# Attention of two layers: values four steps back, transposition two steps back, then scores

## The edit

The order of TensorE and of ScalarE within the steps of a pair is rewritten. On TensorE the scores of steps 0 to 3 are issued at the top of their iterations; from step 4 on an iteration holds values of j-4, turn of j-2, scores of j. On ScalarE an iteration holds the eviction of values j-4, the copy of the turned weights of j-2, the exponential of j, then the weight split of the next pair where there is one. The head of the next pair stands ahead of the last values. VectorE and GpSimd are unchanged.

```diff
@@ att_pe
-        for j in range(J + 3):
-            if j < J:
+        for j in range(J + 4):
+            if j < 4:
                 before(j)
                 scores(j)
-            if j == J + 1 and nxt:
+            if j == J + 3 and nxt:
                 head(nxt[0])
-            if j >= 3:
-                values(j - 3)
-            if 1 <= j <= J:
-                turn(j - 1)
+            if j >= 4:
+                values(j - 4)
+            if 2 <= j <= J + 1:
+                turn(j - 2)
+            if 4 <= j < J:
+                before(j)
+                scores(j)
@@ att_act
-        for j in range(J + 3):
-            if j == J + 2 and nxt:
+        for j in range(J + 4):
+            if j == J + 3 and nxt:
                 head(nxt[0])
-            if j >= 3:
-                out(j - 3)
+            if j >= 4:
+                out(j - 4)
+            if 2 <= j <= J + 1:
+                n = len(steps[j - 2][2]) * P
+                act.wait_ge(A["t"], i * J + (j + 1))
+                act.wait_ge(A["o"], i * J + (j - 1))
+                act.activation(pt[j % npt][0][:, 0:n], slot((j - 2) % 4, 0, n), ACT.Copy).then_inc(A["hi"], 1)
             if j < J:
...
-            if 1 <= j <= J:
-                n = len(steps[j - 1][2]) * P
-                act.wait_ge(A["t"], i * J + (j + 2))
-                act.wait_ge(A["o"], i * J + j)
-                act.activation(pt[(j - 1) % npt][0][:, 0:n], slot((j - 1) % 4, 0, n), ACT.Copy
-                               ).then_inc(A["hi"], 1)
```

## The program it belongs to

```python
s = einsum('bqhd,bkhd->bhqk', q, k) * scale      # layer 1: + bias, local keys and context keys
p = softmax(s, axis=-1)
o = einsum('bhqk,bkhd->bqhd', p, v)
```

## Baseline

| | |
|---|---|
| time, median of 3 runs | 2558.95 us (2555.55 to 2564.67) |
| time of the profiled execution | 2559.43 us |
| its span | 2557.6 us |
| TensorE busy | 2344.2 us (92%) |
| VectorE busy | 1431.1 us (56%) |
| ScalarE busy | 1218.1 us (48%) |
| GpSimd busy | 284.9 us (11%) |
| mean granted clock of TensorE, 226 to 530 us (layer 0 attention) | 0.88 |
| the same, 1380 to 1830 us (layer 1 attention) | 0.89 |

### Its profile

One profiled execution on the slowest core, in us unless ns is written; L12 is line 12 of the kernel. 1 busy time (PEld: TensorE's weight loads), 2 busy tenths in 40 slices (PEclk: granted clock), 3 DMA queues, 4 the chain that ended last, 5 costly groups with the idle time before them and its releaser, 6 DMA issues. The chain is left out here.

```text
span 2557.6 us, 32589 instructions
## 1 busy us (share of the span) xinstructions
PE 2344.2 (92%) x12520; PEld 1976.7 (77%) x12520; DVE 1431.1 (56%) x1973; ACT 1218.1 (48%) x1791; POOL 284.9 (11%) x225
## 2 busy tenths in 40 slices
PE   7987888889999999999998888888787999999997
PEld 2736777777699999989957778788676888888786
DVE  1245555554334443333344555545527999999897
ACT  2324445443243432323244444444336777777776
POOL 0002323331000000000002222222100000000000
PEclk9998888889999999999998988888888999999999
DMA  8052000003132432433241110012009999999997
GB/s 339 25 197 83 9 6 3 0 26 124 74 124 102 155 130 109 173 148 148 99 162 40 39 39 39 39 39 89 1 25 372 357 355 381 375 364 367 375 363 263
DMA packets 41431, 393.82 MB, mean 154 GB/s; under 512 B 5424, under 2 KB 5680, under 8 KB 11952
## 3 DMA queue, kind: packets, MB, share of 16 engines
q1 hardware_dynamic: 37696, 378.91, 38.2%
q0 software_dynamic: 3600, 13.11, 2.0%
HBM read 381.52 MB, written 11.53 MB: 154 GB/s over the span
## 5 line engine op out<-in xcount | busy, mean ns | idle before, releaser
L590 DVE TENSOR_TENSOR w_lo<-raw,w_hi 128x1024 fp32r<-128x1024 f32 (+1 forms) x181 | 211.0, 1171 | 364.1 <-ACT w_hi L585 364.1
L1964 DVE TENSOR_TENSOR w_lo<-raw,w_hi 128x1024 fp32r<-128x1024 f32 x302 | 362.2, 1222 | 27.7 <-ACT w_hi L1581 18.6
L585 ACT ACTIVATE w_hi<-raw 128x1024 fp32r<-128x1024 f32 (+2 forms) x202 | 200.5, 998 | 340.6 <-PE ps L402 325.0
L1581 ACT ACTIVATE w_hi<-raw 128x1024 fp32r<-128x1024 f32 x302 | 319.0, 1060 | 72.5 <-PE ps L402 54.3
L891 POOL TENSOR_TENSOR p<-p,rinv 128x768 f32<-128x768 f32 (+2 forms) x136 | 158.5, 1165 | 1256.9 <-DVE rinv L879 1256.9
L402 PE MATMUL ps<-xm_hi,w_hi 128*128 128x384 f32 x704 | 238.6, 339 | 0.3 <-issue 0.3
L402 PE MATMUL ps<-xm_hi,w_lo 128*128 128x384 f32 x704 | 235.4, 334 | 0.0
L402 PE MATMUL ps<-xm_lo,w_hi 128*128 128x384 f32 x704 | 235.3, 334 | 0.0
L402 PE MATMUL ps<-w_hi,xq_hi 128*128 128x512 f32 (+1 forms) x576 | 223.5, 388 | 1.4 <-DVE xq_lo L1956 1.4
L402 PE MATMUL ps<-w_hi,xq_lo 128*128 128x512 f32 (+1 forms) x576 | 215.8, 375 | 0.0
L402 PE MATMUL ps<-w_lo,xq_hi 128*128 128x512 f32 (+1 forms) x576 | 215.5, 374 | 0.0
(11 more groups left out here) (311 smaller groups left out, 5427.5 us busy)
## 6 DMA issues: line engine op xcount, KB each, us to landing
raw<-stream SPq DMA_DIRECT2D x168, 1536.0 KB, 8.5
raw_e<-stream SPq DMA_DIRECT2D x33, 1536.0 KB, 9.7
mod_e<-stream SPq DMA_DIRECT2D x15, 1536.0 KB, 10.2
mod_x<-stream SPq DMA_DIRECT2D x10, 1536.0 KB, 11.9
biasb<-bias SPq DMA_DIRECT2D x8, 896.0 KB, 4.5
res<-xT SPq DMA_DIRECT2D x1, 3072.0 KB, 10.6
raw<-fourier SPq DMA_DIRECT2D x2, 1536.0 KB, 13.4
raw<-stream SPq DMA_DIRECT2D x6, 512.0 KB, 3.6
```

What stands on the lines that cost most here:

```text
L585: act.activation(whi[r][:, 0:cols], src, ACT.Copy).then_inc(hi_ready[r], 1)
L590: dve.tensor_tensor(wlo[r][:, 0:cols], src, whi[r][:, 0:cols].bitcast(F32), ALU.subtract).then_inc(lo_ready[r], 1)
L1581: act.activation(ring_hi[r][:, :], raw_e[s][:, u % 3, :], ACT.Copy).then_inc(ring_hi_ready[r], 1)
L1964: dve.tensor_tensor(ring_lo[r][:, :], raw_e[s][:, u % 3, :], ring_hi[r][:, :].bitcast(F32), ALU.subtract).then_inc(ring_lo_ready[r], 1)
```

## On the chip

Slower: a run takes 1.6% more time than it did.

The changed kernel takes 2604.75 us (median of three runs, 2598.72 to 2604.81) against 2558.95 us: 1.0157 times the time before, 95% interval 1.0131 to 1.0183 (the quotient of the two medians alone is 1.0179). It is slower, by less than two per cent. The profiled execution has a span of 2596.9 us against 2557.6 us, 39.3 us more (one execution each, for the changed kernel the fastest of its three; the medians are 45.8 us apart).

What follows compares the result with a forecast made beforehand. The prediction took TensorE as the busiest engine in attention, with next scores waiting for ScalarE's eviction. It added 28 us for layer 1 and 4 us for layer 0: 2559 + 32 = 2591, given as 2590 us, range 2566 to 2618.

Steps and rivals of the forecast that it cites:

- the loop: Scores, maximum, exponential, eviction, next scores: in layer 1 the next scores could start 1.1 us later; 3.5 us for each pair.
- the clock: Named without a size and left out of the sum: more idle time could also bring more half clock.
- the gain at the start: Start of each pair: two score groups of 1 to 1.5 us run inside TensorE's wait for the first weights.
- The gain at the start is eaten: Layer 1, start of a pair: scores 4 come no earlier than before, so nothing of the gain is left there.
- the 41.4 us named for the first weights: TensorE's waits for the first weights of every pair, over eight pairs of layer 1, up to 4.9 us at once.
- The head of the next pair: Moves behind one more values on TensorE; in layer 0 nearly 0.9 us a pair was counted as gain.
- The other side: Evictions find slack, 1.5 us at the start of each of 14 pairs stays: 2538 us; chance of faster 0.13.

## Afterwards

### Why the prediction was right on the whole, and where two of its terms were off

The forecast was 2590 us, slower, in a range of 2566 to 2618; 2604.75 us was measured.

**The main cause.** The kernel is slower because ScalarE now evicts the values of step j-3 behind the exponential of step j, so that the scores of j+1, which need that PSUM slot, wait for an exponential that needs the scores of j. With this order of ScalarE alone the kernel took 2621 us, with TensorE's new order alone 2542 us, against 2559 before and 2605 with both. That is the step on which the forecast rested, and it held. In layer 1 the loop costs twice: by its own length, some 3.8 us for a pair (26.7 us in seven pairs are left when matmuls that nobody reads stand in its waits, at a mean granted clock of 0.92), and by the clock, 2.7 us more for a pair in the mean (those matmuls took 18.9 us off seven pairs, 8.8 of them off a single pair). The split between the two is an estimate.

**Layer 1, forecast 3.5 us a pair, 28 us in all; measured 6.5 and 52.** The loop was sized well, as far as that split goes: against its 3.8 us stand the forecast 3.5. The term that was mis-sized is the clock, which the sum left out and named only as a risk. In the kernel before, a pair of layer 1 runs at 0.50 for about twelve microseconds and then at full clock; in five of seven pairs of the changed kernel it was 0.50 for over twenty in all, in two of these because it fell a second time. Why full clock came back so late is not shown: in the pair of the table TensorE worked from 1630.87 to 1642.06 us without a wait and stayed at 0.50, and two other pairs of the same kernel, with the same order, were back at 1.00 more than ten microseconds sooner. The forecast followed the scores through a pair; counted from scores 0 in one pair of each trace (in the changed kernel one of 67.5 us):

| start of scores | before, us | after, us | later | forecast |
|---|---|---|---|---|
| 4 | 16.5 | 16.3 | -0.2 | 0 |
| 5 | 20.7 | 21.6 | 0.9 | 0.5 |
| 6 | 23.9 | 27.7 | 3.9 | 2.7 |
| 7 | 27.0 | 33.0 | 6.0 | 3.8 |

The direct waits for evictions in that pair were only 0.39 and 0.24 us: at half clock the matmuls themselves, nearly twice as long (15 matmuls of values in 3.29 us instead of 1.80), fill the loop. Who reads only the idle time (8 us of 45.6 in seven pairs) puts the loss elsewhere.

**Layer 0, forecast 0.7 us a pair slower, 4 us in all; measured 2.4 us faster, 14 in all.** The waits came in the steps forecast, but larger: 0.37, 1.27 and 1.27 us ahead of scores 7, 8 and 9 of a pair, 2.9 us, where 0.5 us in three or four steps was counted. They replaced others, and the sum of TensorE's waits in five pairs is 53 us before and after. Mis-sized was the gain at the start. The third group of scores fills part of the wait for the first weights (2.31 to 1.24 us), and from the first turn on TensorE is at full clock, where before the first turn and the scores behind it still ran slowly: that turn's six transpositions took 0.88 us instead of 1.54, the next scores 1.29 instead of 2.01. The values of step 0 start 9.5 us after scores 0 instead of 11.9. The forecast had 1.5 us for this, as long as a group of scores takes, without an earlier rise of the clock, and let 0.9 survive; 11.1 of the 11.8 us gained in five pairs are shorter matmuls, not shorter waits. TensorE's order alone brings 3.9 us for a pair here (309.3 against 328.6 us in five), and the loop takes 1.5 of them back. Single executions differ here by some 3 us: three later kernels with the same code in layer 0 took 313.7 to 314.0 us for the five pairs, where the changed kernel took 316.8. The forecast's own terms did not add up either: 1.5 to 2 us of waits against 1.8 us of gains is about nothing, and not the 0.7 us that it put on a pair.

**The two errors had opposite signs**: layer 1 24 us too little, layer 0 18 us too much, and that the total came nearer than its parts is luck.

**"The gain at the start is eaten" in layer 1** held: with TensorE's order alone, seven pairs took 428.9 us against 429.4. The second turn has to wait for its weights until 10.7 us after scores 0 in both kernels, because VectorE starts on step 1 no sooner (6.11 us after scores 0 in both). The gain was also read too large: the forecast let two groups of scores run inside the first wait, but only scores 2 stands ahead of the first turn; scores 3 stands ahead of the second. In one pair the first wait went from 4.85 to 3.96 us and the second from 0.61 to 1.64. And the 41.4 us named for the first weights are 24 waits, some three for a pair.

**The head of the next pair** moved behind one more values group to save nearly 0.9 us in layer 0; the wait behind it in five pairs fell from 4.7 to 2.4 us, 0.5 a pair.

**The other side**, 2538 us if the evictions found slack, is what TensorE's order gives without ScalarE's: 2542 us. The scores had no slack for them.

**What falls.** That the start's order slows layer 1: with it alone seven pairs took 428.9 us. That filling the 4 us of idle time there helps: with matmuls in those waits they took 473.6 us against 475.0. And that the loop's length counts one for one: with the weight split moved out of it (1.05 us in two steps of each pair) the kernel stayed at 2602.6 us. In six of seven pairs the clock was back at 1.00 early, waits of 0.8 to 1.4 us followed, and it fell to the lower level for the work after them; those pairs took 68.2 us, and the one in which it did not fall again took 64.3.

### What to carry to other kernels

When a buffer's release moves behind an operation of a later step, follow who needs that buffer: if the later step's own input comes from the same engine that waits for the release, the pipeline has become a loop as long as the sum of its links. Here it paid to reorder TensorE and to leave the eviction ahead of the exponential. And price short, repeated waits of TensorE by the clock of the matmuls around them as well as by their own length: compare its busy time for the same work (380.8 and 418.4 us here), not only its waits, and look at single pairs before taking a mean.

### What the runs showed of the hardware

Adding work made a kernel faster: 40 matmuls a pair in TensorE's waits, none of them used, took 18.9 us off seven pairs of layer 1 (8.8 of it off one), at a mean granted clock of 0.92 instead of 0.81. With the weight split moved, waits as short as 0.8, 1.17 and 1.40 us, one in each of three steps, stood ahead of a fall from a granted clock of 1.00 in one ten microseconds to a mean of 0.60 in the next. The Trainium skill, on the page "TensorE: Matmul & The Clock Gate", section "A second HAM failure mode: psum-queue depth-cycling", describes frequent micro-idles between groups of matmuls that make the clock swing between its two levels; the pair with the split moved agrees and shows both swings, 0.58 to 1.00 and back to 0.60.

Such waits do not always bring the fall. In two of seven pairs of layer 1 of the changed kernel, waits of 2.1 and 1.4 us at full clock were followed by full clock to the end of the pair. And in layer 0 of the changed kernel two successive steps, 8 and 9 of a pair, waited 1.27 us each ahead of their scores, and the clock held. The windows of TensorE, with 7.38 us busy of ten in the first and the granted clock as the third figure from the end:

```profile
502.80:512.80 10.00, 7.38 (x56) 6.41 (x55) 5.48 (x12) 5.38 (x12) 3.14 (x3) 1.00 0.00 0
512.80:522.80 10.00, 10.00 (x85) 9.78 (x86) 3.99 (x10) 4.97 (x13) 2.49 (x3) 1.00 0.01 2
```

What sets these cases apart the runs do not show.

Filling a wait is no sure cure. Thirty-two matmuls of 104 columns through the 4 us ahead of the first turn of a pair in layer 1, and twelve ahead of the second, only put the half clock off by some microseconds. Why it came although TensorE was hardly idle, these runs do not show.
